# Squares summed on VectorE ahead of one product with ones, in three of the RMS norms

**Profile.** How to read it: one execution, slowest core, us unless ns; L and a number is a source line. 1 busy time by engine, 2 the same in 40 slices (tenths; PEclk the granted TensorE clock), 3 DMA queues, 4 the chain that set the end, 5 groups by cost and what they waited for, 6 DMA issues and landing times.

```text
span 1273.5 us, 22465 instructions; the slowest of 8 cores (1259.5 to 1273.5 us)
## 1 busy us (share of the span) xinstructions
PE 1195.7 (94%) x7537; PEld 620.4 (49%) x7537; DVE 580.8 (46%) x995; ACT 582.8 (46%) x1086; POOL 153.6 (12%) x272
## 2 busy tenths in 40 slices
PE   1898998999999999999989999999999999999996
PEld 1653443445544555555545554554333444444465
DVE  1536354454254574211564343845655633418214
ACT  2456562523544554222577645764454315433122
POOL 5000034110001011101000000112111000101100
PEclk9897998999999999999999999999999999999998
DMA  9998548877466497845636643567565344858992
GB/s 202 173 169 168 129 86 166 165 157 183 81 115 115 83 155 135 137 87 86 149 84 126 143 86 66 102 117 124 92 112 89 51 81 86 138 110 126 166 250 72
DMA packets 50205, 158.00 MB, mean 124 GB/s; under 512 B 6032, under 2 KB 14384, under 8 KB 49840
## 3 DMA queue, kind: packets, MB, share of 16 engines
q0 software_dynamic: 35760, 127.97, 58.5%
q1 hardware_dynamic: 14336, 28.58, 6.7%
HBM read 265.62 MB, written 14.68 MB: 220 GB/s over the span
## 4 chain that ended last, share of the span: by engine, by line
PE 82%; DMA 7%; issue 4%; DVE 3%; ACT 3%; POOL 0%; DVEq 0%; ACTq 0%; POOLq 0%
PE ps L498 35%; PE ps L537 15%; PE ps L744 6%; PE ps L583 5%; PE ps L559 3%; PE ps L761 3%; PE ps L605 2%; DMA wd<-dW 2%; DMA wx<-guW 2%; DMA wm<-adaW 2%; PE ps L697 2%; DMA w<-guW 1%; PE ps L439 1%; PE ps L676 1%; PE ps L466 1%
## 5 line engine op out<-in xcount | busy, mean ns | idle before, releaser
L498 PE MATMUL ps<-hT_p,w 128*128 128x512 bf16 x1344 | 311.0, 385 | 10.0 <-DMA w<-guW 4.6
L498 PEld LDWEIGHTS ps<-hT_p,w 128*128 128x128 bf16 x1344 | 127.1, 99 | 172.5 <-issue 34.4
L498 PE MATMUL ps<-hT_s,w 128*128 128x512 bf16 (+1 forms) x880 | 162.8, 342 | 0.6 <-DMA w<-guW 0.6
L537 PE MATMUL ps<-act_p,wd 128*128 128x512 bf16 x704 | 155.3, 379 | 1.4 <-DMA wd<-dW 1.4
L1131 ACT ACTIVATE sg<-ps 128x512 f32<-128x512 f32 (+1 forms) x110 | 60.9, 558 | 196.5 <-PE ps L498 195.7
L1106 ACT ACTIVATE sq<-ps 128x512 bf16<-128x512 f32 (+1 forms) x107 | 58.3, 545 | 166.1 <-PE ps L537 106.1
L498 PEld LDWEIGHTS ps<-hT_s,w 128*128 128x128 bf16 x880 | 85.2, 98 | 70.5 <-issue 1.4
L1585 DVE TENSOR_TENSOR acc<-acc,sq 128x512 f32<-128x512 f32 (+1 forms) x64 | 40.2, 629 | 158.5 <-ACT sq L1106 158.5
L537 PEld LDWEIGHTS ps<-act_p,wd 128*128 128x128 bf16 x704 | 68.3, 98 | 83.0 <-issue 2.6
L1364 ACT ACTIVATE pT_s<-ps 128x512 bf16<-128x512 f32 x112 | 63.3, 597 | 55.2 <-DVE ps L1889 34.2
L1558 DVE TENSOR_TENSOR act_s<-sg,ps 128x512 bf16<-128x512 f32 (+1 forms) x66 | 40.0, 608 | 101.0 <-PE ps L498 93.8
(11 more groups left out here) (186 smaller groups left out, 1682.3 us busy)
## 6 DMA issues: line engine op xcount, KB each, us to landing
w<-guW POOLq DMA_DIRECT2D x75, 512.0 KB, 7.3
wd<-dW POOLq DMA_DIRECT2D x26, 704.0 KB, 8.3
w<-adaW POOLq DMA_DIRECT2D x28, 512.0 KB, 6.8
wm<-adaW POOLq DMA_DIRECT2D x20, 512.0 KB, 39.0
stage<-xtok_s SPq DMA_DIRECT2D x16, 512.0 KB, 11.2
w<-qkW POOLq DMA_DIRECT2D x16, 512.0 KB, 5.7
bm<-BM POOLq DMA_DIRECT2D x16, 384.0 KB, 7.6
wx<-guW POOLq DMA_DIRECT2D x11, 512.0 KB, 13.8
```

What stands on the lines that cost most here:

```text
L498: m = pe.matmul(b[:, 0:w], lhsT=wt[:, half, dc], rhs=hT_t[g, blk][:, dc], start=dc == 0, stop=dc == 7)
L537: m = pe.matmul(b[:, 0:w], lhsT=wt[:, fc], rhs=act_t[stg_][:, fc, cols(g, blk)], start=fc == 0, stop=fc == NFC - 1)
```

**Starting point.**

| what | value |
|---|---|
| median of 3 executions | 1275.23 us (1272.92 to 1275.89) |
| the profiled execution's own time | 1275.13 us |
| its span, slowest core | 1273.5 us |
| TensorE (PE) busy | 1195.7 us (94%) |
| VectorE (DVE) busy | 580.8 us (46%) |
| ScalarE (ACT) busy | 582.8 us (46%) |
| GpSimd (POOL) busy | 153.6 us (12%) |
| chain that ended last | PE 82%, DMA 7%, issue 4%, DVE 3%, ACT 3% |

**Reference program.**

```python
def _rmsnorm(x, g):
    xf = x.astype(jnp.float32)
    y = xf * lax.rsqrt(jnp.mean(xf * xf, axis=-1, keepdims=True) + EPS)
    return (y * g.astype(jnp.float32)).astype(x.dtype)

xp = xp + gt_mp * _rmsnorm(mp, g[1])
xs = xs + gt_ms * _rmsnorm(ms, g[1])
fp = _rmsnorm(xp, g[2]) * (1.0 + sc_fp) + sh_fp
fs = _rmsnorm(xs, g[2]) * (1.0 + sc_fs) + sh_fs
xp = xp + gt_fp * _rmsnorm(_swiglu(fp, ffn_w_gate[i], ffn_w_up[i], ffn_w_down[i]), g[3])
```

**Patch.** In the norms before s.0, p.a and s.1 the eight squares of each half are added on VectorE in place in `hT` (in bfloat16, in pairs and then in a running sum: 7 adds for each half), and TensorE forms one product of ones with the sum instead of eight. The root, the scaling and the shifts of these norms come one step later, and the norm has one step more. The other norms stay as they are.

```diff
--- before.py
+++ after.py
...
@@ -317,9 +317,9 @@
             i = (P * 2 + kind) * 4 + q
             return U_lo[:, i] if i < 12 else U_hi[:, i - 12]
 
-        def norm_steps(nxt, two):
-
-            return 31 if two else 22
+        def treed(nxt):
+
+            return nxt in ("s.0", "p.a", "s.1")
 
 
         def local_parts(u):
@@ -467,14 +467,27 @@
                 if c == 7:
                     m.then_inc(*MM.up(("st",) + x))
 
+            def summed_stat(stg_, blk):
+                x = (stg_, "pre", blk)
+                b = open_in(pre_ring(stg_, blk), x)
+                pe.wait_ge(*HSUM.of(x + (7, 1)))
+                pe.matmul(b[:, 0:width(stg_[0], blk)], lhsT=ones, rhs=hT_t[stg_[0], blk][:, 7], start=True,
+                          stop=True).then_inc(*MM.up(("st",) + x))
+
             def norm(nxt):
                 prev = before(nxt)
                 bl = outs_of(prev)
+                late = 1 if treed(nxt) else 0
                 post_stat(prev, 7, bl[-1])
                 yield
                 last = nxt[2] == "e"
-                for k in range(1, (31 if len(bl) == 2 else 22)):
-                    if not last:
+                for k in range(1, (31 if len(bl) == 2 else 22) + late):
+                    if treed(nxt):
+                        if k == 13:
+                            summed_stat(nxt, 0)
+                        if len(bl) == 2 and k == 22:
+                            summed_stat(nxt, 1)
+                    elif not last:
                         if 0 <= k - 4 < 8:
                             pre_stat(nxt, k - 4, 0)
                         if len(bl) == 2 and 0 <= k - 13 < 8:
@@ -1058,19 +1071,20 @@
                     for k in range(1, (31 if two else 22)):
                         yield
                     return
-                for k in range(1, (31 if two else 22)):
+                late = 1 if treed(nxt) else 0
+                for k in range(1, (31 if two else 22) + late):
                     if 0 <= k - 2 < 8:
                         square(nxt, 0, k - 2)
                     if two and 0 <= k - 10 < 8:
                         square(nxt, 1, k - 10)
-                    if k == 12:
+                    if k == 12 + late:
                         rstd_of((nxt, "pre", 0))
-                    if k == 21 and two:
+                    if k == 21 + late and two:
                         rstd_of((nxt, "pre", 1))
-                    if 0 <= k - 14 < 8:
-                        shift(nxt, 0, k - 14)
-                    if two and 0 <= k - 23 < 8:
-                        shift(nxt, 1, k - 23)
+                    if 0 <= k - 14 - late < 8:
+                        shift(nxt, 0, k - 14 - late)
+                    if two and 0 <= k - 23 - late < 8:
+                        shift(nxt, 1, k - 23 - late)
                     yield
 
             def free_sum(stg_, blk):
@@ -1491,6 +1505,16 @@
                                          op0=ALU.mult, op1=ALU.add).then_inc(*XUP.up((prev, blk, c)))
                 tn.ended(n, XUP, (prev, blk, c))
 
+            def sum_square(nxt, blk, c):
+                x = (nxt, "pre", blk)
+                h = hT_t[nxt[0], blk]
+                if c % 2:
+                    dve.wait_ge(*SQ.of(x + (c,)))
+                    dve.tensor_tensor(out=h[:, c], in0=h[:, c], in1=h[:, c - 1], op=ALU.add).then_inc(*HSUM.up(x + (c, 0)))
+                if c in (3, 5, 7):
+                    dve.wait_ge(*HSUM.of(x + (c, 0)))
+                    dve.tensor_tensor(out=h[:, c], in0=h[:, c], in1=h[:, c - 2], op=ALU.add).then_inc(*HSUM.up(x + (c, 1)))
+
             def scale(nxt, blk, c):
                 g, x = nxt[0], (nxt, "pre", blk)
                 w = width(g, blk)
@@ -1517,18 +1541,24 @@
                 pl, pk = LAYER[prev[2]], 0 if prev[2] in "fa" else 1
                 dve.wait_ge(*DVEC.of((pl, pk, "g", cd)))
 
-                for k in range(1, (31 if two else 22)):
+                late = 1 if treed(nxt) else 0
+                for k in range(1, (31 if two else 22) + late):
                     if 0 <= k - 1 < 8:
                         tail(nxt, 0, k - 1)
                     if two and 0 <= k - 9 < 8:
                         tail(nxt, 1, k - 9)
+                    if late:
+                        if 0 <= k - 4 < 8:
+                            sum_square(nxt, 0, k - 4)
+                        if two and 0 <= k - 13 < 8:
+                            sum_square(nxt, 1, k - 13)
                     if not last:
-                        if k == 13:
+                        if k == 13 + late:
                             dve.wait_ge(*DVEC.of((LAYER[nxt[2]], 0 if nxt[2] == "a" else 1, "a", cd)))
-                        if 0 <= k - 13 < 8:
-                            scale(nxt, 0, k - 13)
-                        if two and 0 <= k - 22 < 8:
-                            scale(nxt, 1, k - 22)
+                        if 0 <= k - 13 - late < 8:
+                            scale(nxt, 0, k - 13 - late)
+                        if two and 0 <= k - 22 - late < 8:
+                            scale(nxt, 1, k - 22 - late)
                     yield
 
             def ffn_up(stg_, step):
```

More of the change, by code:

```diff
@@ L82 @@
 SIGS = ("mm", "sq", "acc", "hT", "qT", "kT", "sg", "sgd", "kTs", "hp", "bsum", "msb", "lnv", "rstd", "evA", "evD", "prod", "tn", "xup", "bias", "dvec",
-        "ca", "cap", "f0", "bbf", "fdc", "dcfix", "pT", "lnr", "rec", "oO", "stg", "xn", "xsq", "xln", "xrs", "xab", "xuv", "xu", "xsc",
+        "ca", "cap", "f0", "hsum", "bbf", "fdc", "dcfix", "pT", "lnr", "rec", "oO", "stg", "xn", "xsq", "xln", "xrs", "xab", "xuv", "xu", "xsc",
         "cst", "sct", "l_c", "l_g", "l_b", "l_s", "l_f", "l_xo", "l_xh", "l_dx", "l_bmc", "out")
@@ L144, in emit @@
         XN, XSQ, XLN, XRS, XAB, XUV, XU, XSC = (sig[n] for n in ("xn", "xsq", "xln", "xrs", "xab", "xuv", "xu", "xsc"))
-        HP, ACC, CAP, F0 = sig["hp"], sig["acc"], sig["cap"], sig["f0"]
+        HP, ACC, CAP, F0, HSUM = sig["hp"], sig["acc"], sig["cap"], sig["f0"], sig["hsum"]
         CST, SCT, SGD, KTS, BSUM = sig["cst"], sig["sct"], sig["sgd"], sig["kTs"], sig["bsum"]
```

**Predicted.** TensorE, busy for 94% of the span, was taken to bound the three stretches. Removed products give 28 x 0.22 + 7 x 0.125 = 7.0 us, less 0.6 for new waits, net 6.4: 1268.8 us, between 1264.5 and 1274.0.

**After the run.** The edit hardly moved the run time (-0.35%).

In the first comparison the changed kernel took 1270.85 us against 1275.76 us before (medians of 20 executions each), ratio 0.9965 with a 95% interval of 0.9956 to 0.9974. In a second one, beside two experiments, it took 1268.30 against 1273.11 us (5 and 11 executions), ratio 0.9962 (0.9949 to 0.9976). So it is faster by 0.35 to 0.38%, 4.5 to 4.8 us by the ratios. The profiled execution has a span of 1268.0 us on its slowest core, 5.5 us under the one before. Ratios and means leave out executions in which the cores of one die (0 to 3 or 4 to 7) had a lower granted clock than the others, and where cores 4 to 7 had one of 0.94 in every execution, cores 0 to 3 alone are read.

A forecast was written before the change was run, and what follows sets the result against it.

The forecast's parts named there:

- The price of a product: Products with ones on TensorE under the three norms: 0.22 us per 512 columns, 0.125 per 288; 7.0 us go in all.
- VectorE keeps up: Under the first norm's stage: at most 4.6 us of VectorE work per 4.7 us group of products, adds at most 629 ns.
- Nobody waits for a sum at once: In the three norms: the product with ones is placed two steps behind the last add, so no immediate wait.
- 0.6 us off for small new waits: Allowance over the stretches where the change acts: 0.6 us taken off the 7.0 us gain, a net 6.4 us.
- The way to the slower side: VectorE falls behind, TensorE waits for banks: all 35 adds exposed cost 22 us against 7 gained, about 1290 us; slower: 0.04.

**Why the prediction was right in direction and too high in size.**

The main cause of the measured outcome is TensorE's time. Under these three norms it has work waiting at all times but for short waits for weights (none in the first of the three stages, 0.7 and 1.7 us in the others), and a product with ones of 512 columns pushes everything behind it by 0.215 us, one of 288 by 0.125. The change takes 28 and 7 of them away, 6.9 us. With these products put back on idle data, and all else of the change kept, the kernel took 1274.50 us against 1274.77 before (ratio 0.9997, 0.9984 to 1.0010); with them removed and neither adds nor later step, 1265.88 against 1273.11 (0.9940).

- *The price of a product, taken from the spacing of starts and not from its record.* Right. The record says 0.38 us; 7 wide and 7 narrow ones fewer made the down product under which the first norm runs 2.37 us shorter on all cores, where the spacing gives 2.4. By the records it would have been 4.7 us (7 x 0.38 + 7 x 0.29).
- *VectorE keeps up.* Right, with margin: an add takes 0.42 us at 512 bfloat16 columns where 0.63 was taken as the upper bound. With the adds out the kernel took 1268.03 us and with them 1268.30, in one comparison.
- *Nobody waits for a sum at once, as the product with ones is two steps behind the last add.* Right, and the distance is needed: with that product, the root and what follows one step earlier and the adds where they were, TensorE stood 1.96 us and 0.6 us for the adds, and the mean over the four cores read was 2.4 us under the kernel before; with the adds left out as well it was 6.6 us under.
- *0.6 us off for small new waits, a net 6.4 us.* This is the term that was mis-sized: 4.5 to 4.8 us were measured, so 2.1 to 2.4 us of the 6.9 were given back. One part is shown: the root one step later lands between the silus of the sample group's two halves, with two table loads of 1.28 us; TensorE waits 0.38 us for the second silu on all cores, and the stage is 0.5 us longer than without the later step. By the times the later step costs more: with the adds out in both, 1268.03 us with it and 1265.88 without, 1.5 us in the mean over the cores. The traces don't show where the other 1 us of that falls.
- *More waits for weights.* The prediction doesn't name them, and they don't explain the loss. In the up product under which the second norm runs they rose from a mean of 0.6 and 0.7 us (two profiles with the 40 products) to 1.0 and 1.2 (two of the changed kernel), but over the stages of the three norms and the sample group's down product they sum to 4.1 and 4.7 us with the 40 products and to 4.3 and 4.7 without. With halved weight loads there the change gave 5.2 us, which can't be told from 4.9.
- *What remains.* The stages under which the norms run lost 6.1 to 6.6 us in the mean of the cores. The cores of one execution are up to 16 us apart (1252.2 to 1268.0 us) and the metric takes the last, but that isn't where the gain goes: in the second comparison the mean over all cores and executions fell from 1266.0 to 1261.0 us, as little as the slowest core. So some 1 to 1.5 us are given back outside of these stages or lie in the scatter of single profiles. One stage differs: the attention products of the prompt group, right behind, took 119.2 and 119.3 us in the two profiles of the changed kernel, 118.7 without the adds and 117.9 without adds and later step (119.7 before). What does that was not isolated, and the cause of this part stays open.
- *The way to the slower side, a VectorE that falls behind and holds up evictions.* It didn't happen; the adds took 13.9 us in all, and in the stages of the three norms TensorE never waits for them at the place where the change put them.

The side was right; the size was 1.3 to 1.4 times too high because the loss was guessed and not read. A part of it could have been looked for in the trace before: in the up product under which the second norm runs ScalarE did two silus, a shift, a table load, two functions of the root and a shift, 4.9 us without a break (476.18 to 481.11), and then loaded the other table again; a move of that by one step in a stage whose groups alternate between halves changes which silu it delays.

**What to carry to other kernels.**

Where TensorE has no gaps, price a product by how far it pushes the next start, and a handful of reductions by ones moved to a half-idle VectorE are then worth their spacing, in full at the place and somewhat less at the end. Give each engine's in-order list a look when work is moved by a step: here the distance saves 2.6 us of waiting for the adds, and puts a root with two table loads between two evictions. When the stages of a profile gain more than the time does, don't put the difference down to the slowest core before comparing the mean over all cores and executions: here both fell by the same 5 us. And sum a wait over all stages before calling it grown: here the waits for weights rose in one stage and not in the sum.

**What the runs showed of the hardware that was not expected.**

A pause of TensorE of the same length was followed by a lower clock on two cores and not on two others. In the kernel with the adds but everything behind them one step earlier, TensorE waited 1.96 us on cores 0 to 3. On cores 0 and 3 the granted clock stayed at 1.00. On cores 1 and 2 it fell to 0.50, that is 1.2 GHz, after work had begun again at 397.27 and 398.29 us (core 1: 0.66 from 398 to 400 us, 0.50 to 402, 0.99 to 404), and it rose again with TensorE busy all the while. The 44 products behind the pause took 11.34 us instead of 9.66 on core 1, so there the pause cost 1.7 us more than its length. Core 1 in the stretch from 400 to 402 us (busy times of the five engines, then the granted clock, the DMA share and GB/s):

```profile
400.00:402.00 2.00, 2.00 (x7) 0.67 (x5) 0.00 (x0) 0.00 (x0) 0.00 (x0) 0.50 0.00 0
```

The cores differ in waits for weights within one execution. In the first profile of the changed kernel s.0's down product took 63.5, 65.3, 64.2 and 63.5 us on cores 0, 2, 5 and 6, with 3.2 to 3.9 us of waits for its weights, and 59.9 to 60.2 us on cores 1, 3, 4 and 7 with none. Before the change every core waited, 0.8 to 3.5 us. Here is the wait of TensorE for these weights on core 5 of the changed kernel (us, times, longest):

```profile
PE ps L550 <- DMA wd<-dW: 3.9, 3, 2.2
...
```

In this profile one core of each pair of neighbours waits and the other doesn't. In the second profile of the same kernel it isn't so: cores 2 and 3 wait 1.3 and 1.4 us, and cores 6 and 7 wait 1.4 and 1.8. Loads of 704 KB land after a median of 8.2 us (8.3 before), and one such load serves 7.5 us of s.0's down product (59.8 / 8, with halved loads). With two buffers a load that lands much later than the median makes this stage wait; which core is served later, and why, no run isolated.
